# Gate and up products split by rows and columns, with two foldings each, and slot gates taken as a maximum on VectorE

## The chip, the cores and the metric

The kernel runs on one core of a Trainium2 chip, in one launch. The metric is the device time in microseconds (us). In the text PE is TensorE, DVE is VectorE, ACT is ScalarE, POOL is GpSimd and SP is SyncE, which here only starts transfers.

## The reference, cut to what matters

One layer of a streaming encoder over 256 tokens of width 2048: a projection, two groups of attention heads, an output projection, a layer norm, a hierarchical mixture of experts, a second layer norm. The change touches the mixture of experts alone:

```python
# xt: (256, 2048); 4 groups of 8 experts; each token has one group and two experts in it
gate = (one_hot(g_idx, 4)[:, :, None] * gate_e[:, None, :]).astype(x.dtype)
y = jnp.zeros_like(xt)
for gi in range(N_GROUPS):
    h = (jax.nn.silu(jnp.einsum('td,edf->tef', xt, w_gate[gi]))      # w_gate: (8, 2048, 512)
         * jnp.einsum('td,edf->tef', xt, w_up[gi]))                  # w_up:   (8, 2048, 512)
    y = y + jnp.einsum('tef,efd->td', h * gate[:, gi, :, None], w_down[gi])  # (8, 512, 2048)
```

Everything is 32-bit floating point. The three weights of the 32 experts are most of what the kernel reads.

## The kernel before, in words

Attention and routing come first (up to about 370 us); they are not touched, but for one small addition on DVE at their end. Then PE, DVE, ACT and POOL run a loop over the first 31 experts and, inside it, over blocks of 32 slots. An expert with more than 32 tokens has several blocks, so the number of blocks is read from memory. The last expert has a loop of its own, after the layer norm of what the other 31 gave.

**Weights.** Each expert has six halves of 2 MB: gate, up and down, two each. They go round nine places in SBUF (four ring tiles with two halves each, and `reg_v`). SP issues them in order. The load into a place waits until the half that was in it has been read by the last block of its expert: `sp.wait_ge(half_read[before_j], ends)` with the counters `gate_begun`, `gate_filled`, `up_begun`, `up_filled`, `y_begun`, `y_filled`. So SP runs up to nine halves, one and a half experts, ahead, and the last block of an expert with several blocks is the one that frees places.

**One block on PE**, in the order of its queue (line numbers of the kernel before):

- `gate_or_up` (L1640) for gate and then up. The stationary operand is 32 slots (128 rows by 32 columns), the moving operand 512 columns of a weight. Four products stand side by side in the array, one for each quarter q of a chunk of rows, and each quarter sums into its own 32 partitions of one PSUM bank. So the sum over the four quarters is still to be made.
- `scatter(0)` (L1623): the results of the block before go back to token order for the first 128 tokens, in banks 4 to 7; `sum_filled` tells DVE.
- `folded` for gate (L1630): four products of 128x128 with a matrix `fold` (128x32), which add the four quarters up and turn the result, so that hidden columns stand on partitions. `gateT_filled` tells ACT, which takes the exponential for silu.
- `select` (L1600): the tokens of the next block are gathered.
- `scatter(1)` (L1623), which needs banks 4 to 7 again and so waits for DVE's addition (`sum_added`, L1216).
- the transposes of `place` (L1683) and two products of it with a column of ones (L1686), which give each slot its gate; `place_turned` tells DVE.
- `folded` for up (L1630, `upT_filled`), `turn_selected` (L1606) and, after a wait for `placeT_ready` and `h_ready`, `down_product` (L1651).

**The same block on DVE**, also in order: the copy of the up bank to `gu` (L1212, after `up_filled`), the addition of the scattered rows (L1216, after `sum_filled`), three steps of silu (L1219, L1221, L1223), the slot gates (L1225) and the 0/1 matrix `placeT` (L1226), both after `place_turned`, the product with up (L1230, which gives `h_ready`), the normed gather for the next block (L1180, L1183), the second addition (L1234) and the low part of the block's result (L1237). ACT copies the gate bank to `gu` (L906).

Hidden column 4p + c of the weights has to end on partition p of chunk c, as the down weights are laid out in that way. Before, the two copies to `gu` did this regrouping: they read PSUM in order and wrote with a step of 128 elements.

## Time and profile before

| | |
|---|---|
| time, median of 3 runs | 1313.13 us (1310.98 to 1315.4) |
| time of the profiled execution | 1312.98 us |
| its span, first to last instruction | 1311.3 us |
| PE busy | 1092.1 us, 83% of the span |
| DVE busy | 581.1 us, 44% |
| ACT busy | 311.8 us, 24% |
| POOL busy | 168.0 us, 13% |
| DMA | 471.43 MB, mean 360 GB/s over the span |

The span is what the trace covers; 1.68 us of the profiled execution's time lie around it. Busy shares are means over stages that differ: in the first 370 us the core computes attention, afterwards it streams the experts' weights. Matmuls are pipelined and their ends are modelled, so one row's start to the next row's start tells more than a duration. Each 32-bit matmul of the program leaves two records in the trace: the 32 products of gate and up in a block are 64 records.

### The profile page before, as it was taken

The page shows a single profiled execution, that of the slowest core. Times are in us where ns is not written, and L with a number is a line of the kernel's source. Part 1 is how long each engine was busy: PE and PEld are TensorE (multiplying, and loading weights), DVE is VectorE, ACT ScalarE, POOL GpSimd, SP SyncE. Part 2 cuts the span into 40 slices and gives each one's busy share as a digit, 9 for nine tenths or more (in the row PEclk, how much of TensorE's full clock was granted, in tenths as well). Part 3 has the DMA queues.
Part 4 walks back from the last instruction along what each step waited for, and adds up shares of the span by engine and source line. Part 5 has one row for each costly group of instructions (what it writes and reads, how often), then busy time and mean ns, then how long its engine had stood idle before and what let it go on. Part 6 is the DMA issues. An engine that isn't in the chain of part 4 may idle for free.

```text
span 1311.3 us, 21523 instructions
## 1 busy us (share of the span) xinstructions
PE 1092.1 (83%) x8236; PEld 600.2 (46%) x8236; DVE 581.1 (44%) x820; ACT 311.8 (24%) x529; POOL 168.0 (13%) x391
## 2 busy tenths in 40 slices
PE   9999999999989776679877976797677776768986
PEld 8998889778844222223322432242222322223442
DVE  6544555665365243224433543252233424224565
ACT  5433476884151000001100100110000000001122
POOL 3000023331021010001100111010000101000110
PEclk9999999999989799888987999898888879888998
DMA  9755554547789999999999999999999999998796
GB/s 348 213 190 193 178 167 164 195 144 268 314 358 427 428 427 428 427 429 427 427 427 428 427 427 428 428 426 430 425 428 428 427 428 427 428 426 360 318 426 286
DMA packets 64299, 471.43 MB, mean 360 GB/s; under 512 B 9445, under 2 KB 9541, under 8 KB 39265
## 3 DMA queue, kind: packets, MB, share of 16 engines
q1 hardware_dynamic: 62432, 464.42, 86.4%
q0 software_dynamic: 1232, 4.31, 0.9%
q10 hardware_dynamic: 560, 1.59, 0.4%
q8 instruction: 61, 1.00, 0.3%
q14 instruction: 14, 0.11, 0.0%
HBM read 467.78 MB, written 2.41 MB: 359 GB/s over the span
## 4 chain that ended last, share of the span: by engine, by line
DMA 48%; PE 48%; ACT 2%; DVE 2%; issue 1%; ACTq 0%; POOL 0%; DVEq 0%; POOLq 0%
DMA ring<-in_w_up 29%; DMA ring<-in_w_gate 18%; PE ps L1640 10%; PE ps L1343 8%; PE ps L1345 7%; PE ps L1344 7%; PE ps L1651 4%; PE ps L1600 2%; PE ps L1630 2%; PE ps L1623 1%; PE ps L1388 1%; PE ps L1396 1%; PE ps L1606 1%; PE ps L1414 1%; PE ps L1506 0%
## 5 line engine op out<-in xcount | busy, mean ns | idle before, releaser
L1640 PE MATMUL ps<-ring,reg_q 128*32 128x512 f32 x2144 | 320.5, 734 | 176.5 <-DMA ring<-in_w_up 88.2
L1640 PEld LDWEIGHTS ps<-ring,reg_q 128*32 128x32 f32 x2144 | 76.8, 122 | 400.6 <-issue 241.0
L1212 DVE COPY reg_q<-ps 128x512 f32<-128x512 f32 x36 | 38.0, 1055 | 470.8 <-PE ps L1640 470.8
L978 DVE TENSOR_TENSOR ring_r<-ring,ring_r 128x2048 fp32r<-128x2048 f32 x50 | 114.8, 2309 | 40.8 <-ACT ring_r L764 40.5
L1343 PE MATMUL ps<-reg_t_r,ring_r 128*128 128x256 f32 x416 | 120.7, 290 | 0.8 <-DVE ring_r L1050 0.6
L1344 PE MATMUL ps<-reg_x_r,ring_r 128*128 128x256 f32 x416 | 117.5, 283 | 0.0
L1345 PE MATMUL ps<-reg_t_r,ring_r 128*128 128x256 f32 x416 | 117.5, 283 | 0.0
L1651 PE MATMUL ps<-ring,work 128*32 128x512 f32 x1008 | 115.8, 595 | 1.1
L764 ACT CAST ring_r<-ring 128x2048 fp32r<-128x2048 f32 x50 | 94.2, 1902 | 28.3 <-DMA ring<-in_w_in 28.3
L682 POOL COPY pick_gate<-work 128x2 f32 x36 | 6.7, 187 | 695.4 <-PE ps L1686 693.8
L906 ACT COPY reg_q<-ps 128x512 f32<-128x512 f32 x36 | 37.7, 1048 | 215.6 <-PE ps L1640 215.6
L908 ACT ACTIVATE work<-ps 128x128 f32<-128x128 f32 x36 | 10.0, 278 | 308.8 <-PE ps L1630 308.8
L1343 PEld LDWEIGHTS ps<-reg_t_r,ring_r 128*128 128x128 f32 x416 | 79.5, 191 | 5.9 <-issue 5.9
L1216 DVE TENSOR_TENSOR reg_x<-ps,reg_x 128x2048 f32<-128x2048 f32 x36 | 82.0, 2277 | 0.4
L1234 DVE TENSOR_TENSOR reg_x<-ps,reg_x 128x2048 f32<-128x2048 f32 x36 | 82.1, 2282 | 0.0
L1630 PEld LDWEIGHTS ps<-fold,reg_q 128*128 128x128 f32 x592 | 73.6, 195 | 16.5 <-issue 16.5
L1630 PE MATMUL ps<-fold,reg_q 128*128 128x32 f32 x592 | 80.9, 281 | 0.0
L1344 PEld LDWEIGHTS ps<-reg_x_r,ring_r 128*128 128x128 f32 x416 | 79.7, 191 | 0.0
L1345 PEld LDWEIGHTS ps<-reg_t_r,ring_r 128*128 128x128 f32 x416 | 79.5, 191 | 0.0
L1600 PE MATMUL ps<-reg_t,pick 128*32 128x512 f32 x608 | 76.6, 623 | 0.5 <-DVE blocks L1170 0.5
L913 ACT ACTIVATE reg_q_r<-ps,small 128x512 fp32r<-128x512 f32 x36 | 24.7, 687 | 212.5 <-PE ps L1651 212.5
L1651 PEld LDWEIGHTS ps<-ring,work 128*32 128x32 f32 x1008 | 34.4, 109 | 57.6 <-issue 55.1
(272 smaller groups left out, 1409.9 us busy)
## 6 DMA issues: line engine op xcount, KB each, us to landing
ring<-in_w_gate SPq DMA_DIRECT2D x64, 2048.0 KB, 37.3
ring<-in_w_down SPq DMA_DIRECT2D x54, 2048.0 KB, 40.5
ring<-in_w_up SPq DMA_DIRECT2D x53, 2048.0 KB, 40.3
ring<-in_w_in SPq DMA_DIRECT2D x35, 1024.0 KB, 5.2
reg_v<-in_w_up SPq DMA_DIRECT2D x11, 2048.0 KB, 40.2
reg_v<-in_w_down SPq DMA_DIRECT2D x10, 2048.0 KB, 41.9
ring<-in_w_out SPq DMA_DIRECT2D x16, 1024.0 KB, 5.1
reg_v<-ext_dram POOLq DMA_DIRECT2D x8, 512.0 KB, 6.2
```

Of the source, the lines that this page charges most:

```text
L764: a.copy(hi_part(i), raw_part(i)).then_inc(part_hi, 1)
L978: v.tensor_tensor(lo_part(i), raw_part(i), hi_part(i).bitcast(f32), ALU.subtract).then_inc(part_split, 1)
L1212: v.tensor_copy(gu_turned[:, 1], ps[:, 1, :].rearrange("p (m c) -> p m c", c=FC)).then_inc(up_sb, 1)
L1216: v.tensor_tensor(acc[:, 0, :], ps[:, 4:8, :].rearrange("p j f -> p (j f)"), acc[:, 0, :], ALU.add).then_inc(sum_added, 1)
L1234: v.tensor_tensor(acc[:, 1, :], ps[:, 4:8, :].rearrange("p j f -> p (j f)"), acc[:, 1, :], ALU.add).then_inc(sum_added, 1)
L1343: p.matmul(out_, fh, mh, start=first, stop=False)
L1344: p.matmul(out_, fh, ml, start=False, stop=False)
L1345: return p.matmul(out_, fl, mh, start=False, stop=last)
L1600: ins = p.matmul(ps[q * BLOCK:(q + 1) * BLOCK, 2, :], pick[:, t, :], x1p_by_step[:, q], start=t == 0, stop=t == TILES - 1)
L1630: ins = p.matmul(ps[:, bank, c * BLOCK:(c + 1) * BLOCK], gu[:, m, c * P:(c + 1) * P], fold[:, :], start=True, stop=True)
L1640: ins = p.matmul(ps[q * BLOCK:(q + 1) * BLOCK, m, :], xeT[:, 2 * h + c, q * BLOCK:(q + 1) * BLOCK], w[:, c * 4 + q, :], start=h == 0 and c ...
L1651: ins = p.matmul(ps[j * BLOCK:(j + 1) * BLOCK, 1, :], hT[:, 2 * h + c, :], wd[:, c, j * 512:(j + 1) * 512], start=h == 0 and c == 0, stop= ...
```

## The change

Four products still stand side by side in the array, but they are now two row quarters (k) by two column halves (f), each with 256 moving columns. Per half of a weight there are 16 products in place of 8, with the same number of columns in all, and each stationary piece of 32 slots is loaded twice as often. A PSUM bank now holds 256 columns with four kinds of partial sums. The folding matrix `fold_two` (128x64) adds two groups of partitions instead of four, so that there are two foldings of 64 columns in place of four of 32. The regrouping of hidden columns moves from the copies to the moving operand: of a row of a weight, half f takes elements 4m + 2f + d, first all m for d = 0, then all m for d = 1, so consecutive elements are four elements (16 bytes) apart. The copies to `gu` are 256 columns in order. `down_product` takes the chunks of `hT` in another order. The two products with ones go away; DVE takes a slot's gate as the maximum of the transposed `place`, over 256 columns (its entries are the gate or zero). `fold_two` is made by one addition on DVE ahead of the loop.

```diff
-        gu = reg_q[:, 1024:2048].rearrange("p (m f) -> p m f", m=2)
-        gu_turned = reg_q[:, 1024:2048].rearrange("p (u c m) -> p u m c", u=2, c=FC)
+        gu = reg_q[:, 1024:1536].rearrange("p (m f) -> p m f", m=2)
...
+        fold_two = ln_sums[:, :, :].rearrange("p w n -> p (w n)")[:, 0:2 * BLOCK]
...
-                    a.copy(gu_turned[:, 0], ps[:, 0, :].rearrange("p (m c) -> p m c", c=FC)).then_inc(gate_sb, 1)
+                    a.copy(gu[:, 0, :], ps[:, 0, 0:FE // 2]).then_inc(gate_sb, 1)
...
+            v.tensor_tensor(fold_two, ident[:, 0:2 * BLOCK], ident[:, 2 * BLOCK:], ALU.add).then_inc(fold_two_ready, 1)
             take_xe(1, 1)
...
-                    v.tensor_copy(gu_turned[:, 1], ps[:, 1, :].rearrange("p (m c) -> p m c", c=FC)).then_inc(up_sb, 1)
+                    v.tensor_copy(gu[:, 1, :], ps[:, 1, 0:FE // 2]).then_inc(up_sb, 1)
...
-                    v.tensor_copy(slot_gate, ps[:, 1, TILES * P:TILES * P + 1])
+                    v.tensor_reduce(slot_gate, ps[:, 1, 0:TILES * P], axis=AX, op=ALU.max)
...
-                for c in range(FC):
-                    ins = p.matmul(ps[:, bank, c * BLOCK:(c + 1) * BLOCK], gu[:, m, c * P:(c + 1) * P],
-                                   fold[:, :], start=True, stop=True)
+                for c in range(2):
+                    ins = p.matmul(ps[:, bank, c * 2 * BLOCK:(c + 1) * 2 * BLOCK], gu[:, m, c * P:(c + 1) * P],
+                                   fold_two, start=True, stop=True)
...
-                    for c in range(2):
-                        for q in range(QUARTERS):
-                            ins = p.matmul(ps[q * BLOCK:(q + 1) * BLOCK, m, :],
-                                           xeT[:, 2 * h + c, q * BLOCK:(q + 1) * BLOCK], w[:, c * 4 + q, :],
-                                           start=h == 0 and c == 0, stop=h == 1 and c == 1)
+                    for c in range(4):
+                        for k in range(2):
+                            for f in range(2):
+                                rows = slice((2 * k + f) * BLOCK, (2 * k + f + 1) * BLOCK)
+                                q = 2 * (c % 2) + k
+                                by_chunk = w[:, c // 2 * 4 + q, :].rearrange("p (m u d) -> p u d m", u=2, d=2)
+                                ins = p.matmul(ps[rows, m, 0:FE // 2].rearrange("p (d m) -> p d m", d=2),
+                                               xeT[:, 2 * h + c // 2, q * BLOCK:(q + 1) * BLOCK], by_chunk[:, f],
+                                               start=h == 0 and c == 0, stop=h == 1 and c == 3)
...
-                            ins = p.matmul(ps[j * BLOCK:(j + 1) * BLOCK, 1, :], hT[:, 2 * h + c, :],
+                            ins = p.matmul(ps[j * BLOCK:(j + 1) * BLOCK, 1, :], hT[:, 2 * c + h, :],
...
-                    for t in range(TILES):
-                        ins = p.matmul(ps[:, 1, TILES * P:TILES * P + 1], place[:, t, :, :].rearrange("p q n -> p (q n)"),
-                                       ones[:, 0:1], start=t == 0, stop=t == TILES - 1)
```

On PE, one block of the loop over the first 31 experts reads as follows before (`ps` is PSUM, `ring` the weights, `reg_q` holds `xeT`, `gu` and the results, `reg_t` the tokens):

```order
L1640 MATMUL ps<-ring,reg_q 32x512 x32
L1668 ISA
L1623 MATMUL ps<-reg_q_r,w_route_r 128x512 x8
L1630 MATMUL ps<-fold,reg_q 128x32 x4
L1673 REGISTER_ALU
L1600 MATMUL ps<-reg_t,pick 32x512 x8
L1675 REGISTER_ALU
L1623 MATMUL ps<-reg_q_r,w_route_r 128x512 x8
L1683 MATMUL ps<-ident,place 128x128 x2
L1686 MATMUL ps<-ones,place 128x1 x2
L1630 MATMUL ps<-fold,reg_q 128x32 x4
L1690 REGISTER_ALU
```

The same stretch of PE's queue after the change, where `ln_sums` is the tile that holds `fold_two`:

```order
L1646 MATMUL ps<-ring,reg_q 32x256 x64
L1675 ISA
L1625 MATMUL ps<-reg_q_r,w_route_r 128x512 x8
L1632 MATMUL ps<-ln_sums,reg_q 128x64 x2
L1680 REGISTER_ALU
L1602 MATMUL ps<-reg_t,pick 32x512 x8
L1682 REGISTER_ALU
L1625 MATMUL ps<-reg_q_r,w_route_r 128x512 x8
L1690 MATMUL ps<-ident,place 128x128 x2
L1632 MATMUL ps<-ln_sums,reg_q 128x64 x2
L1694 REGISTER_ALU
```

Nothing changes its place: the products double in number at half the columns, each folding is two products of 64 columns, and the products with `ones` are gone from between the transposes and the second folding.

On DVE, the part of the block from the copy of up to the product that gives `h_ready`, before (`small` holds the slot gates, `w_route_r` is `placeT`, `work` silu and `hT`):

```order
L1212 COPY reg_q<-ps 128x128x4
L1214 ISA
L1215 REGISTER_ALU
L1216 TENSOR_TENSOR reg_x<-ps,reg_x 128x2048
L1219 TENSOR_SCALAR work<-work 128x128
L1220 ISA
L1221 RECIPROCAL work<-work 128x128
L1222 REGISTER_ALU
L1223 TENSOR_TENSOR work<-ps,work 128x128
L1224 REGISTER_ALU
L1225 COPY small<-ps 128x1
L1226 TENSOR_SCALAR w_route_r<-ps 128x256
```

And after:

```order
L1214 COPY reg_q<-ps 128x256
L1216 ISA
L1217 REGISTER_ALU
L1218 TENSOR_TENSOR reg_x<-ps,reg_x 128x2048
L1221 TENSOR_SCALAR work<-work 128x128
L1222 ISA
L1223 RECIPROCAL work<-work 128x128
L1224 REGISTER_ALU
L1225 TENSOR_TENSOR work<-ps,work 128x128
L1226 REGISTER_ALU
L1227 TENSOR_REDUCE small<-ps 128x1
L1228 TENSOR_SCALAR w_route_r<-ps 128x256
```

The order is the same; the first copy is half as long and in order, and the copy of one column has become a reduction.

## Rows read from the trace of the kernel before

**Rows 1.** Stretches of 4 us: busy time by engine, PEclk (granted clock), DMA share, GB/s.

```profile
380.00:384.00 4.00, 4.00 (x32) 1.07 (x28) 0.00 (x0) 0.76 (x1) 1.75 (x5) 0.72 0.57 197
...
1200.00:1204.00 4.00, 4.00 (x43) 1.46 (x39) 2.32 (x2) 0.69 (x1) 0.43 (x2) 1.00 0.99 418
...
1212.00:1216.00 4.00, 3.97 (x38) 2.64 (x42) 3.06 (x7) 0.59 (x1) 1.76 (x3) 1.00 0.00 0
...
1224.00:1228.00 4.00, 4.00 (x41) 1.84 (x36) 2.65 (x2) 0.28 (x1) 0.00 (x0) 1.00 1.02 434
```

**Rows 2.** The page's chain that ended last, shares by engine.

```profile
DMA 48%; PE 48%; ACT 2%; DVE 2%; issue 1%; ACTq 0%; POOL 0%; DVEq 0%; POOLq 0%
```

**Rows 3.** Timeline of SP's queue: start, us, issue of weight halves.

```profile
380.57 0.35 SPq L530 DMA_DIRECT2D ring<-in_w_up  x1
...
1170.82 49.70 SPq L530 DMA_DIRECT2D ring<-in_w_up  x2
```

**Rows 4.** Timeline of PE: start, us, what [idle before <-releaser].

```profile
1188.26 3.37 PE L1640 MATMUL ps<-ring,reg_q 128*32 128x512 f32 x16 [2.03 <-DMA ring<-in_w_up]
...
1258.07 1.92 PE L1640 MATMUL ps<-ring,reg_q 128*32 128x512 f32 x16 [0.83 <-DMA ring<-in_w_up]
```

**Rows 5.** Timeline of PE through one block, start to start.

```profile
1201.38 3.64 PE L1640 MATMUL ps<-ring,reg_q 128*32 128x512 f32 x32
...
1208.38 0.74 PE L1623 MATMUL ps<-reg_q_r,w_route_r 32*128 32x512 f32 x8
...
1211.91 0.74 PE L1623 MATMUL ps<-reg_q_r,w_route_r 32*128 32x512 f32 x8
...
1212.86 0.50 PE L1686 MATMUL ps<-ones,place 128*128 128x1 f32 x4
1213.22 1.06 PE L1630 MATMUL ps<-fold,reg_q 128*128 128x32 f32 x8
1214.12 0.63 PE L1606 MATMUL ps<-ident,reg_q 128*128 128x128 f32 x4
1214.78 3.64 PE L1651 MATMUL ps<-ring,work 128*32 128x512 f32 x32
1218.21 3.64 PE L1640 MATMUL ps<-ring,reg_q 128*32 128x512 f32 x32
```

**Rows 6.** Timeline of DVE in the same block.

```profile
1208.51 1.06 DVE L1212 COPY reg_q<-ps 128x512 f32<-128x512 f32 x1 [5.33 <-PE ps L1640]
1209.41 2.28 DVE L1216 TENSOR_TENSOR reg_x<-ps,reg_x 128x2048 f32<-128x2048 f32 x1
1211.61 0.22 DVE L1219 TENSOR_SCALAR work<-work 128x128 f32<-128x128 f32 x1
...
1213.40 0.16 DVE L1225 COPY small<-ps 128x1 f32<-128x1 f32 x1 [0.27 <-PE ps L1686]
1213.48 0.41 DVE L1226 TENSOR_SCALAR w_route_r<-ps 128x256 fp32r<-128x256 f32 x1
1214.39 0.29 DVE L1230 TENSOR_TENSOR work<-ps,work 128x128 f32<-128x128 f32 x1 [0.50 <-PE ps L1630]
```

**Rows 7.** Timeline of the last expert's block, PE and ACT.

```profile
1296.18 1.08 PE L1630 MATMUL ps<-fold,reg_q 128*128 128x32 f32 x8
1296.31 0.59 ACT L944 COPY reg_q<-ps 128x512 f32<-128x512 f32 x1 [1.61 <-PE ps L1600]
...
1297.71 3.64 PE L1651 MATMUL ps<-ring,work 128*32 128x512 f32 x32
```

**Rows 8.** Lines by form: busy us, mean ns of one, idle before.

```profile
L906 ACT COPY reg_q<-ps 128x512 f32<-128x512 f32 x36 | 37.7, 1048 | 215.6 <-PE ps L1640 215.6
...
L910 ACT COPY reg_q<-ps 128x512 f32<-128x512 f32 x36 | 21.1, 586 | 60.6 <-PE ps L1600 60.6
```

**Rows 9.** Timeline of PE in the output projection.

```profile
357.49 0.40 PE L1344 MATMUL ps<-ring_r,reg_t_r 128*128 128x512 f32 x1
357.73 0.40 PE L1345 MATMUL ps<-ring_r,reg_t_r 128*128 128x512 f32 x1
```

More of the change, by code:

```diff
@@ L282, in build @@
         fold_ready = sem("fold_ready")
+        fold_two_ready = sem("fold_two_ready")
         xg_ready = sem("xg_ready")
@@ L936, in _ @@
                 act.wait_ge(gate_filled, n + 1)
-                a.copy(gu_turned[:, 0], ps[:, 0, :].rearrange("p (m c) -> p m c", c=FC)).then_inc(gate_sb, 1)
+                a.copy(gu[:, 0, :], ps[:, 0, 0:FE // 2]).then_inc(gate_sb, 1)
                 act.wait_ge(ye_split, n + 1)
@@ L1283, in _ @@
                 dve.wait_ge(up_filled, n + 1)
-                v.tensor_copy(gu_turned[:, 1], ps[:, 1, :].rearrange("p (m c) -> p m c", c=FC)).then_inc(up_sb, 1)
+                v.tensor_copy(gu[:, 1, :], ps[:, 1, 0:FE // 2]).then_inc(up_sb, 1)
                 dve.wait_ge(exp_ready, n + 1)
@@ L1654, in down_product @@
                     ins.then_inc(read, 1)
+            pe.wait_ge(fold_two_ready, 1)
             for e in range(EXPERTS - 1):
```

## The prediction

> **What bounds the kernel now.** I read the busy time in stretches of 4 us first, for the DMA share. Before the expert loop it is low; at 380 to 384 it is still 0.57; from there on it is at 1.0 in every stretch up to 1204 us, then it falls to zero at 1212 to 1216, and from 1224 it is full again [rows 1]. So the stream of expert weights is the bound for 820 us, and whatever PE, DVE or ACT save in a block there only makes them wait longer for the next half. The chain that ended last agrees: DMA and PE have 48% each [rows 2], and PE's part is attention, the start and the end of the stream, and the stretches in which several blocks follow each other without a wait.
>
> Three places can move the end. The first is the start of the stream: SP issues the tenth half at 380.57 us, when PE has read the first half of gate [rows 3]. The second is the hole at 1212. SP's queue shows why: two loads of up halves are merged into one row from 1170.82 to 1220.52, so SP stood for almost 50 us [rows 3]. Its next place is free only when the third and last block of expert 28 reads its first gate half; nine halves ahead are not enough for three blocks. That wait starts from a landing: PE gets the last up half of that expert from DMA at 1188.26 [rows 4], does the rest of the first block, all of the second, and the first quarter of the third block's products. This piece of 32 us is PE time, and after it the halves that are left come at full rate. The third place is the end: PE waits 0.83 us for the last up half of expert 30, at 1258.07 [rows 4], and from there the rest of the block, the layer norm and the last expert's block follow without a wait for DMA that matters.
>
> **The change part by part.** What a block costs where PE is the bound is the distance from 1201.38 to 1218.21, 16.83 us [rows 5]. Of that, gate and up take 7.0 us (1201.38 to 1208.38): 64 records, four at once.
>
> *The foldings.* Eight records of a folding take 0.90 us from 1213.22 to 1214.12 [rows 5], 0.11 us each, for 32 moving columns: the load of 128 stationary columns sets that. Half as many with 64 columns save 0.45 us, twice per block. *The products with ones* take from 1212.86 to 1213.22 [rows 5]; without them 0.36 us go. PE alone would save 0.45 + 0.45 + 0.36 = 1.26 us per block.
>
> *DVE then decides.* PE starts the down product at 1214.78 because `h_ready` comes at 1214.68, the end of L1230 [rows 5, 6]. The copy of up to `gu` is 1.06 us for 512 columns with a step; 256 columns from PSUM in order cost what L1226 shows for 256, 0.41 us [rows 6]. The saving of 0.65 us isn't paid out in full, as the addition L1216 behind it also waits for the scatter, whose records start at 1208.38 and end 0.74 us later [rows 5]; with 0.11 us from PE's end to DVE's start (second folding to L1230: 1214.28 to 1214.39) the addition starts at 1209.23 in place of 1209.41 [rows 6]. From its start to the end of the silu steps all stays: those ended 0.27 us ahead of 1213.40, so now at 1212.95. The wait of 0.27 us goes, since the transposes are through without the ones. The maximum over 256 columns of PSUM has no row; I take the 0.41 us of L1226, against 0.16 for the copied column. L1226 and L1230 follow, each starting about 0.08 us before the end of the one ahead, as L1226 does now: 1213.28, 1213.65, end at 1213.94. The wait of 0.50 us for the second folding goes too. `h_ready` moves from 1214.68 to 1213.94: **0.74 us per block**, not 1.26. PE would have been ready at 1213.8. The bounds: 1.26 us if DVE is faster than I think, and 0.33 us if the maximum costs double.
>
> *The products themselves.* Columns in all stay the same, loads of stationary operands double, and the moving operand steps by 16 bytes. No row shows PE reading with a step. The lower end is no cost: records of four at once use 7.0 us / 16 = 0.44 us for 512 columns, or 0.85 ns per column, while products in the rounded type take a column in about 0.47 ns (357.49 to 357.73) [rows 9]; 32-bit products read at about half the pace that a single stream reaches. The nearest row for the upper end is a copy with such a step: on ACT 1048 ns against 586 ns in order, about twice [rows 8]; that would be 7.0 us more per block. I take no cost, because a factor of two in reading is what the slow 32-bit pace can hide; but four streams at once read 4 / 0.85 = 4.7 columns per ns, more than any single one here, so this isn't safe, and it is the large risk of the change.
>
> The Trainium skill speaks against it: Advanced Engine Details and Errata, section SBUF Cachelines, says that SBUF has 16-byte cachelines, that at least two hits on one are needed to absorb the access latency, and that a different line at each access costs performance. ACT's rows agree with that; no run here shows it for PE. By that rule the time would be the second case's 1345 us instead of 1310.
>
> *Cover.* ACT's shorter copy of gate has nothing waiting for it: its folding comes after a scatter. The addition for `fold_two` is at most 0.22 us, as L1219 needs for twice the columns [rows 6]; it stands ahead of the first normed gather, and if nothing covers it, it shifts the stream's start and so everything. I take 0.1 us. SP's and POOL's instructions stay in number and order.
>
> **The sum.** Start: +0.1. From 1188.26 to the reissue at 1220.19: two block ends, 2 x 0.74 = 1.5. Expert 30's block after 1258.07: 0.74. The last block: its first folding saves 0.45; its second would too, but then the copy of the gathered rows (ending at 1296.90, moved by 0.45) is later than the folding, so 0.6 in all, with the down product at 1297.1 in place of 1297.71 [rows 7]. In total 1.5 + 0.74 + 0.6 - 0.1 = 2.7 us. The other blocks of the 36 in the loop wait for DMA at some point and pay nothing. The profiled execution took 1312.98 us, 0.15 under the median; so 1310.2, and against the median 1310.4: I say 1310.
>
> **The rivals.**
>
> *Twice as long products* (slower). Each costs 7.0 us per block more. At the start the clock is at its lower level in part (0.72 granted [rows 1]) and takes columns slowly anyway: nothing. From 1188.26 to 1220.19: a quarter, a whole and a quarter block of products, 1.5 x 7.0 = 10.5. From 1220.19 to 1258.07: three quarters, one block, three quarters, 2.5 x 7.0 = 17.5, less the 0.83 of waiting [rows 4] and two block ends of 0.74, so 15.2. Then a quarter and the last block, 8.8. With 34.5 - 2.7 the time is 1345. It decides early: only 2.75 of these blocks come without slack, so 1.0 us per block, products 15% longer, eats the gain. For it: the steps on ACT and DVE; four streams. Against: the slow pace of 32-bit products.
>
> *The four streams take turns*: products four times as long, 21 us more. A block then needs 16.83 - 0.74 + 21 = 37 us, over the 29.4 us in which six halves of 2.1 MB come at 428 GB/s, and PE bounds the loop: 380 for the start, 36 x 37 for the blocks, of which there are 36 [rows 8], and for the end the 53 us from 1258.07 to the span's end less most of a block, plus 21: about 1770 us.
>
> *The full PE saving*: DVE is no limit, 1.26 us per block and 0.9 in the last: 3 x 1.26 + 0.9 - 0.1 = 4.6, 1308.4.
>
> *Nothing to measure*: the maximum costs double, 0.33 per block, 3 x 0.33 + 0.5 = 1.5, or the products are some 10% longer: 1311 to 1314.
>
> **How the numbers follow.** The forecast has 0.50, the full saving 0.09, nothing to measure 0.11, twice as long 0.21, turns 0.09. About 0.3%, 3.9 us, is what a measurement of this kernel can tell from no change. The forecast's own range, 1308 to 1312, reaches over it a little: I count 0.11 of it as faster, 0.39 as the same. With the full saving, faster is 0.20; same is 0.39 + 0.07; slower is 0.04 of the nothing case, 0.21 and 0.09. The range goes from 1307, a bit under the full saving, to 1350 for the doubled products, and leaves out the turns.
>
> **What would show it.** Gate and up of one block with all halves there, start to start: 6.9 to 7.0 us if right, 14 or 28 if not. Foldings of 0.45 us, no L1686, a wait of PE for `h_ready` of some 0.2 us ahead of the down product, block distance 16.1 us. The maximum at 0.41 us. SP's long wait ending some 1.4 us earlier, at the same distance to the last up half. If the DMA share has holes in other places, around experts with two blocks, products have become longer. The prediction is wrong if the products cost more than a tenth more.

## The result, and the profile after

The changed kernel takes 1348.52 us (1347.11 to 1350.76, 4 runs), the kernel before 1314.17 beside it (4 runs): ratio 1.0265, 95% interval 1.0251 to 1.028. The forecast of 1310 was wrong in sign; the time lies in the range of 1307 to 1350, where the rival "twice as long products" gave 1345; the range went up so far for that rival alone. The profiled execution after has a span of 1346.7 us.

First the 4-us stretches of after (the columns are those of [rows 1]):

```profile
380.00:384.00 4.00, 4.00 (x43) 1.42 (x36) 0.00 (x0) 0.00 (x0) 1.73 (x6) 0.99 0.54 176
...
1212.00:1216.00 4.00, 4.00 (x44) 1.37 (x36) 0.00 (x0) 0.00 (x0) 0.00 (x0) 1.00 0.26 111
1224.00:1228.00 4.00, 4.00 (x43) 1.44 (x36) 2.94 (x3) 0.69 (x1) 1.27 (x5) 1.00 0.00 0
1232.00:1236.00 4.00, 4.00 (x44) 1.42 (x39) 0.00 (x0) 0.37 (x1) 0.00 (x0) 1.00 0.86 348
```

The hole in the DMA share is longer: in [rows 1] the stream is full again at 1224, here it is at zero then and comes back at 1232. PE is busy in all of them. The chain that ended last, by engine and by line, says the same against [rows 2]: PE has 57% in place of 48%, and the products (L1646) alone 25%.

```profile
PE 57%; DMA 31%; DVE 6%; issue 3%; ACT 2%; ACTq 0%; POOL 0%; DVEq 0%; SPq 0%; POOLq 0%
PE ps L1646 25%; DMA ring<-in_w_up 19%; DMA ring<-in_w_gate 12%; PE ps L1345 7%; PE ps L1347 7%; PE ps L1346 7%; PE ps L1657 6%; DVE work L1223 2%; DVE reg_x L1218 1%; PE ps L1625 1%; PE ps L1390 1%; PE ps L1398 1%; DVE w_route_r L1228 1%; PE ps L1416 1%; PE ps L1508 0%
```

SP's queue of after, the tenth half and the long wait [rows 3]:

```profile
380.98 0.35 SPq L531 DMA_DIRECT2D ring<-in_w_up  x1
...
1174.12 56.98 SPq L531 DMA_DIRECT2D ring<-in_w_up  x2
```

The start moved by 0.4 us only. The wait in the hole ends at 1231.10 in place of 1220.52. Then PE: the products with the last up half of expert 28 in its first block (the row that answers to 1188.26 in [rows 4]), and its second block, which answers to [rows 5]:

```profile
1190.49 3.81 PE L1646 MATMUL ps<-ring,reg_q 128*32 128x256 f32 x32 [0.98 <-DMA ring<-in_w_up]
...
1203.14 7.55 PE L1646 MATMUL ps<-ring,reg_q 128*32 128x256 f32 x64
1210.47 3.85 PE L1646 MATMUL ps<-reg_v,reg_q 128*32 128x256 f32 x32
1214.11 3.86 PE L1646 MATMUL ps<-ring,reg_q 128*32 128x256 f32 x32
1217.90 0.74 PE L1625 MATMUL ps<-reg_q_r,w_route_r 32*128 32x512 f32 x8
1218.57 0.66 PE L1632 MATMUL ps<-ln_sums,reg_q 128*128 128x64 f32 x4
1219.16 1.93 PE L1602 MATMUL ps<-reg_t,pick 128*32 128x512 f32 x16
...
1221.97 0.56 PE L1632 MATMUL ps<-ln_sums,reg_q 128*128 128x64 f32 x4
1222.37 0.61 PE L1608 MATMUL ps<-ident,reg_q 128*128 128x128 f32 x4
1223.38 3.64 PE L1657 MATMUL ps<-ring,work 128*32 128x512 f32 x32 [0.41 <-DVE w_route_r L1228]
1226.82 7.55 PE L1646 MATMUL ps<-ring,reg_q 128*32 128x256 f32 x64
```

Gate and up take 14.76 us (1203.14 to 1217.90) where they took 7.0: 128 records, four at once every 0.46 us for 256 columns, 1.8 ns per column against 0.85. From their end to the down product it is 5.48 us, against 6.40 in [rows 5]. So the block's end became shorter by 0.92 us and its products longer by 7.76. (A 32-bit product leaves two records; where this text or an expectation counts 64 or 128 per block, it counts records.) DVE in that block's end [rows 6]:

```profile
1218.03 0.43 DVE L1214 COPY reg_q<-ps 128x256 f32<-128x256 f32 x1 [13.08 <-PE ps L1646]
1218.69 2.29 DVE L1218 TENSOR_TENSOR reg_x<-ps,reg_x 128x2048 f32<-128x2048 f32 x1 [0.23 <-PE ps L1625]
...
1222.13 0.29 DVE L1225 TENSOR_TENSOR work<-ps,work 128x128 f32<-128x128 f32 x1
1222.34 0.41 DVE L1227 TENSOR_REDUCE small<-ps 128x1 f32<-128x256 f32 x1
1222.67 0.41 DVE L1228 TENSOR_SCALAR w_route_r<-ps 128x256 fp32r<-128x256 f32 x1
1223.01 0.28 DVE L1232 TENSOR_TENSOR work<-ps,work 128x128 f32<-128x128 f32 x1
```

And the last block on PE [rows 7]:

```profile
1312.21 7.57 PE L1646 MATMUL ps<-ring,reg_q 128*32 128x256 f32 x64 [2.43 <-ACT ring L928]
...
1333.14 3.64 PE L1657 MATMUL ps<-ring,work 128*32 128x512 f32 x32
```

The whole loss can be added up from such rows, in three pieces.

The first goes up to the end of SP's wait, 10.6 us (1220.52 to 1231.10). Of these, 2.2 lie ahead of the landing of expert 28's last up half (1188.26 and 1190.49), and the run with the columns in order, below, has 2.0 of them (1190.30) without the step. The piece behind the landing grew by 8.35 (32.26 to 40.61): 7.76 for the second block's products, 2.0 for the first quarter of the third's, 0.4 for the last quarter of the first's, less two block ends, 1.8. That last quarter cost so little because in the profile of before it ran at the lower clock, as the granted clock there shows (the third number from the end, 0.50):

```profile
1190.00:1191.00 1.00, 1.00 (x12) 0.16 (x4) 0.00 (x0) 0.00 (x0) 0.00 (x0) 0.50 1.04 442
```

The second goes from there to the first product of the last block, 63.4 us before (that product started at 1283.92) and 81.1 after: 17.7. These are two and three quarters of a block at 7.76, less 0.83 of waiting and three block ends of 0.92 (17.75).
The third goes from there to the last down product, 13.8 before and 20.9 after: 7.1. In sum that is 35.4, the difference of the spans (1311.3 and 1346.7).

### The profile page after: what moved, and what is told of

Read it like the earlier page. It is cut to its first block, busy times and chain, and to the rows that moved or that the text cites. A ratio compares the mean times of both kernels' runs of the same rounds, so it can differ in the third digit from the quotient of the medians.

```text
span 1346.7 us, 25380 instructions
## 1 busy us (share of the span) xinstructions
PE 1244.0 (92%) x10164; PEld 655.7 (49%) x10164; DVE 562.7 (42%) x821; ACT 287.1 (21%) x529; POOL 167.7 (12%) x391
## 4 chain that ended last, share of the span: by engine, by line
PE 57%; DMA 31%; DVE 6%; issue 3%; ACT 2%; ACTq 0%; POOL 0%; DVEq 0%; SPq 0%; POOLq 0%
PE ps L1646 25%; DMA ring<-in_w_up 19%; DMA ring<-in_w_gate 12%; PE ps L1345 7%; PE ps L1347 7%; PE ps L1346 7%; PE ps L1657 6%; DVE work L1223 2%; DVE reg_x L1218 1%; PE ps L1625 1%; PE ps L1390 1%; PE ps L1398 1%; DVE w_route_r L1228 1%; PE ps L1416 1%; PE ps L1508 0%
## 5 line engine op out<-in xcount | busy, mean ns | idle before, releaser
L1646 PE MATMUL ps<-ring,reg_q 128*32 128x256 f32 x4288 | 504.7, 634 | 61.0 <-DMA ring<-in_w_gate 33.8
L1646 PEld LDWEIGHTS ps<-ring,reg_q 128*32 128x32 f32 x4288 | 173.2, 127 | 382.6 <-issue 330.1
L1214 DVE COPY reg_q<-ps 128x256 f32<-128x256 f32 x36 | 15.3, 425 | 539.8 <-PE ps L1646 539.8
L1602 PE MATMUL ps<-reg_t,pick 128*32 128x512 f32 x608 | 73.1, 598 | 0.5 <-DVE blocks L1171 0.5
L907 ACT COPY reg_q<-ps 128x256 f32<-128x256 f32 x36 | 13.4, 373 | 272.4 <-PE ps L1646 272.4
L1345 PE MATMUL ps<-ring_r,reg_t_r 128*128 128x512 f32 (+1 forms) x160 | 59.7, 373 | 0.0
L1346 PE MATMUL ps<-ring_r,reg_t_r 128*128 128x512 f32 (+1 forms) x160 | 58.9, 368 | 0.0
```

The source lines that it names most:

```text
L1345: p.matmul(out_, fh, mh, start=first, stop=False)
L1346: p.matmul(out_, fh, ml, start=False, stop=False)
L1602: ins = p.matmul(ps[q * BLOCK:(q + 1) * BLOCK, 2, :], pick[:, t, :], x1p_by_step[:, q], start=t == 0, stop=t == TILES - 1)
L1646: ins = p.matmul(ps[rows, m, 0:FE // 2].rearrange("p (d m) -> p d m", d=2), xeT[:, 2 * h + c // 2, q * BLOCK:(q + 1) * BLOCK], by_chunk[:, f],
```

## Experiments

**Theory:** PE takes twice as long over a moving operand that is read with a step of 16 bytes. **Rival A:** the cause is twice as many products, each with its load of a stationary operand and 256 columns. **Rival B:** two of the four streams now read the same stretches of SBUF.

**The columns in order.** The changed kernel, without the step:

```diff
-by_chunk = w[:, c // 2 * 4 + q, :].rearrange("p (m u d) -> p u d m", u=2, d=2)
-p.matmul(ps[rows, m, 0:FE // 2].rearrange("p (d m) -> p d m", d=2), xeT[...], by_chunk[:, f], ...)
+p.matmul(ps[rows, m, 0:FE // 2], xeT[...], w[:, c // 2 * 4 + q, f * FE // 2:(f + 1) * FE // 2], ...)
-gu[:, m, c * P:(c + 1) * P]
+gu[:, m, :].rearrange("p (m d) -> p d m", d=2)[:, c]
+down_halves = w_down.rearrange("l g e (h p c) n -> (l g e) h p (c n)", h=2, p=P)
```

> The changed kernel, with gate's and up's moving columns in order: half f of a product's columns is 256f to 256f+255, without a step. Hidden columns are then split otherwise, so the two halves of the down weights are loaded as rows 256f+2m and 256f+2m+1 on partition m (16 KB per partition in one piece as before), and the foldings' stationary operand reads gu with a step of two columns. All products, foldings, copies and the maximum stay in number and size. Theory (the step of 16 bytes makes PE's reading of the moving operand last): products of one block 7.0 us as before, four at once every 0.21 us in place of 0.456, and with a block end shorter by the 0.92 us measured after, 1314.2 - 3 x 0.92 - 0.6 = about 1311 us (1309 to 1312). Rival A (twice as many products, each with its load of a stationary operand and only 256 columns): products stay at about 14.7 us, 1348 us. Rival B (two of the four streams read the same stretches of SBUF and get in each other's way): 7.0 us here too; the run with the step alone tells it from the theory.

Measured: 1314.84 us (12 runs) against 1313.5 (29 runs), ratio 1.0009, interval 1.0 to 1.0017. PE in the second block of expert 28:

```profile
1201.82 3.64 PE L1647 MATMUL ps<-ring,reg_q 128*32 128x256 f32 x64
...
1208.84 0.74 PE L1627 MATMUL ps<-reg_q_r,w_route_r 32*128 32x512 f32 x8
...
1214.33 3.64 PE L1659 MATMUL ps<-ring,work 128*32 128x512 f32 x32 [0.38 <-DVE w_route_r L1230]
1217.76 3.66 PE L1647 MATMUL ps<-ring,reg_q 128*32 128x256 f32 x64
```

The products are back at 7.02 us, with the same 128 records and loads. Rival A falls. The block end is 5.49 us and the block's distance 15.94 (16.83 in [rows 5]), yet the time is not shorter than before. The theory said 1311: a second question, taken up below.

**The step alone,** in the kernel before:

```diff
-p.matmul(ps[q * BLOCK:(q + 1) * BLOCK, m, :], xeT[...], w[:, c * 4 + q, :], ...)
+by_chunk = w[:, c * 4 + q, :].rearrange("p (m c) -> p c m", c=FC)
+p.matmul(ps[q * BLOCK:(q + 1) * BLOCK, m, :].rearrange("p (c m) -> p c m", c=FC), xeT[...], by_chunk, ...)
-v.tensor_copy(gu_turned[:, 1], ps[:, 1, :].rearrange("p (m c) -> p m c", c=FC))
+v.tensor_copy(gu[:, 1, :], ps[:, 1, :])
```

> The kernel before with the step alone: 64 products of 512 columns per block in four row quarters, as before, but the moving operand is read with a step of four columns (16 bytes), so that the columns come out in the order of the four chunks, and gate and up are copied to gu in order. Foldings, products with ones and the slot gates are those of before. Theory (step): about 14.7 us of products per block, and the time near the changed kernel's: its 1348.5 plus three block ends longer by some 0.4 us, so 1349 to 1352. Rival A (number of products): 7.0 us, and 1312 to 1314. Rival B (two streams on the same stretches): here the four streams read four different stretches, so 7.0 us as well, 1312 to 1314.

Measured: 1355.51 us (4 runs), ratio 1.0316, interval 1.0301 to 1.0331. PE in the block of which the next scatter starts at 1220.64:

```profile
1206.00 7.51 PE L1641 MATMUL ps<-ring,reg_q 128*32 128x512 f32 x32
...
1220.64 0.74 PE L1623 MATMUL ps<-reg_q_r,w_route_r 32*128 32x512 f32 x8
```

14.64 us with the old number of products and four streams on four different stretches. The step alone does it; B falls too. The time is 3.5 us above the range expected, 1349 to 1352. The profile shows why. Behind the landing of expert 28's last up half five block ends are longer by 0.9 us each, where three by 0.4 were counted. And this landing comes at 1192.45, 2.0 us later than in the changed kernel, as the stream has two more holes, at 734 to 738 and at 854 to 860 us. Of the second:

```profile
856.00:860.00 4.00, 4.00 (x20) 0.71 (x16) 0.60 (x1) 0.00 (x0) 0.00 (x0) 1.00 0.33 78
```

The DMA share there is 0.33, and 1.01 in the kernel before and 1.03 in the changed one.

**Two reads in the same 16 bytes.** Once the moving operand takes neighbouring pairs of every four columns, once every second column:

```diff
+pairs = w[:, c // 2 * 4 + q, :].rearrange("p (m u d) -> p u m d", u=2, d=2)        # pairs[:, f]
+by_chunk = w[:, ..., f * FE // 2:(f + 1) * FE // 2].rearrange("p (m d) -> p d m", d=2)   # step of two
```

> The changed kernel, where each stream reads two neighbouring columns (8 bytes) of every four: the same 256 columns of each half, in the order of the rows, so each 16 bytes are touched by two reads that follow each other and not by one. PSUM takes them in that order, and the foldings' stationary operand reads gu with a step of two columns. Work and weights' loads are those of the changed kernel. Theory in its narrow form (what counts is how many reads in a row fall into the same 16 bytes, two being enough): products 7.0 us, 1309 to 1312. Theory in its wide form (what counts is how many 16-byte pieces a stream touches, here 128 for 256 columns against 64 in order): between, some 10 to 14.7 us, 1325 to 1348. Rival A (number of products): 14.7 us, 1348. Rival B (two streams on the same stretches): 14.7 us, 1348, since the two halves still share all stretches.

> The kernel with the columns in order, but each product reads its 256 neighbouring columns as 128 even ones and then 128 odd ones: a step of 8 bytes, so that two reads in a row fall into the same 16 bytes, and PSUM takes the chunks in the order in which the foldings read them. Theory in its narrow form (two reads in a row of the same 16 bytes are enough): 7.0 to 7.3 us of products per block, as with the neighbouring pairs, and 1313 to 1316 us. Theory in its wide form (any step costs, or each 16-byte piece that is fetched twice counts): 10 to 14.7 us, 1330 to 1350.

Measured: 1315.12 us (11 runs; 1.001, interval 1.0 to 1.0019) for the pairs, above the 1309 to 1312 expected, as the columns in order are, and 1316.77 (10 runs; 1.0023, interval 1.0014 to 1.0033) for the step of two, a little over what was expected. First and last row of one block's products and the scatter behind them, pairs and then step of two:

```profile
1201.79 3.88 PE L1646 MATMUL ps<-ring,reg_q 128*32 128x256 f32 x64
...
1209.23 0.74 PE L1625 MATMUL ps<-reg_q_r,w_route_r 32*128 32x512 f32 x8
```

```profile
1200.51 3.81 PE L1648 MATMUL ps<-ring,reg_q 128*32 128x256 f32 x64
...
1207.88 0.73 PE L1627 MATMUL ps<-reg_q_r,w_route_r 32*128 32x512 f32 x8
```

7.44 and 7.37 us: 5 to 6% over the order, not twice. The narrow form holds but for this remainder: two reads in a row in the same 16 bytes are nearly enough, though the pairs touch all 16-byte pieces of the 512 columns as the changed kernel does.

**One stream at a time.** The loops over c and over the four row groups change places, in the changed kernel and in the one with the columns in order:

```diff
-for c in range(4):
-    for k in range(2):
-        for f in range(2):
+for k in range(2):
+    for f in range(2):
+        for c in range(4):
```

> The changed kernel with the step of 16 bytes, but the products ordered so that the four of one row group follow each other, and the four streams run one after the other in place of side by side. Theory E (the limit is one place that all streams share: four streams take a new 16 bytes every 1.78 / 4 = 0.45 ns, so a stream alone isn't held up): a product of 256 columns takes no longer than 32-bit products without a step do alone, about 0.22 us, so 28 us per block, and about 1770 us as worked out for streams that take turns. Theory F (each stream waits for its own reads, 1.78 ns for each): 0.456 us per product, 58 us per block and some 2850 us.

> The kernel with the columns in order, streams one after the other as in the run with the step, where 128 products took 30.8 us, 0.24 us each. Theory E (a stream alone isn't held up by the step): nearly the same here, 28 to 30.8 us per block and 1780 to 1873 us. Theory F': if a stream alone without a step is much faster, some 15 to 20 us per block, then the step costs a lone stream something too.

Measured, one execution each: 1873.09 us with the step, 1359.71 in order. From PE's time line, one block's products of the first; of the second the first row of them and the scatter behind them:

```profile
1011.44 30.80 PE L1646 MATMUL ps<-ring,reg_q 128*32 128x256 f32 x128
```

```profile
1210.05 7.50 PE L1647 MATMUL ps<-ring,reg_q 128*32 128x256 f32 x61
...
1225.27 0.74 PE L1627 MATMUL ps<-reg_q_r,w_route_r 32*128 32x512 f32 x8
```

Start to start (the scatter behind the first row comes at 1042.17) that is 30.73 and 15.22 us. Theory E came near with its number for the first run (28 us, 1770) and is refuted by the second: a lone stream pays twice too (0.94 against 0.46 ns per column). Theory F had the time of a lone stream wrong. So the step isn't a contest between streams: it doubles whatever the reading takes, one stream or four.

**The slot gates alone,** in the kernel before:

```diff
-for t in range(TILES):
-    ins = p.matmul(ps[:, 1, TILES * P:TILES * P + 1], place[:, t, :, :]..., ones[:, 0:1], ...)
-v.tensor_copy(slot_gate, ps[:, 1, TILES * P:TILES * P + 1])
+v.tensor_reduce(slot_gate, ps[:, 1, 0:TILES * P], axis=AX, op=ALU.max)
```

> The kernel before with only the slot gates changed: no products with ones, and VectorE takes the maximum over the 256 columns of the transposed places. Products and foldings are those of before. From the changed kernel's rows the maximum takes 0.41 us in place of 0.16, and 0.36 us go on PE: the end of the silu steps no longer waits 0.27 us, the maximum ends where the copied column did, and the wait of 0.50 us for the second folding shrinks by 0.36. So 0.3 to 0.4 us per block end, three of which count: 1313 us, within what can be told from no change (1312 to 1314.5). The rivals to the theory on the products say the same; a time above 1316 would say that a part of the loss comes from the maximum.

Measured: 1314.75 us (11 runs), ratio 1.0009, interval 1.0 to 1.0017; expected were 1312 to 1314.5. No part of the large loss is here. But in its profile the layer norm began 2.2 us earlier, and the end of the span gained 0.2.

**Where the shorter block ends went.** In these profiles there are two places where PE's products run at the lower clock behind a wait. The kernel in order:

```profile
1257.97 3.29 PE L1647 MATMUL ps<-ring,reg_q 128*32 128x256 f32 x32 [2.88 <-DMA ring<-in_w_up]
```

```profile
1284.73 5.28 PE L1647 MATMUL ps<-ring,reg_q 128*32 128x256 f32 x64 [2.46 <-ACT ring L930]
```

The first are the products with expert 30's last up half, in [rows 4] after 0.83 us of waiting and in 1.92 us; the second are those of the last block after the layer norm, 3.64 us before. At the first place the wait has become longer; at the second it has not (2.46 against 2.43 us), and why the clock fell there in this execution and not in that of before stays open. Two places, so two edits. The first shortens the wait after the layer norm:

```diff
-            pe.wait_ge(shift_taken, OUT_UNITS)
+            pe.wait_ge(shift_taken, 1)
...
                 gate_or_up(e, 0, gate_begun, gate_filled)
+                pe.wait_ge(shift_taken, OUT_UNITS)
```

> The kernel with the columns in order, and one wait of PE ahead of the last expert's block made shorter: its first gate products write one PSUM bank, so they wait for the first of ACT's four copies there (1 x 0.51 us) and not for all four (2.06 us); the wait for all four stands behind the gate products. In the run without this, PE stood idle 2.5 us until 1284.73 us and then ran the gate products at the lower clock, 5.28 us in place of 3.64 before. Theory C (what the shorter block ends win is given back where PE waits and its clock falls): with 0.5 us of waiting the clock stays up, so besides the 1.9 us of the wait some 1.3 us come back, and the time is 1311 to 1311.7, at or under that of the kernel before with the same edit. Rival D (the win is lost in the stream or elsewhere ahead of the layer norm): only the 1.9 us, 1312.9 us, over that of the kernel before with the same edit by the 1.3 us measured without it.

> The kernel before with the same shorter wait ahead of the last expert's block alone: PE starts its gate products after the first of ACT's four copies. From the rows of before: 1283.92 becomes about 1282.05, and nothing behind it waits for another engine up to the down product, so 1.9 us less: 1311.6 us (1311 to 1312.5). In the profile of before the gate products ran at full clock after the wait of 2.4 us (3.64 us), so here the clock gives nothing back by that profile; if the clock falls there in some executions, the median gains up to 0.8 us more.

> The kernel before with the short wait ahead of the last block and the slot gates by VectorE's maximum alone. Without the short wait this change of the slot gates read 1314.75 against 1313.5; its profile showed the block ends shorter, the layer norm 2.2 us earlier, and then the last block's gate products at the lower clock after a wait of PE: 5.14 us in place of 3.64. Theory C for this place: with the short wait the clock stays up, so at least the 1.5 us come back beyond the wait: 1310 to 1311, at or under the 1311.0 of the kernel before with the short wait. Rival (the maximum itself costs about 1 us somewhere): 1312.3.

Measured: in order 1313.34 us (11 runs; 0.9997, interval 0.9987 to 1.0008), the kernel before 1310.97 (11 runs; 0.9981, 0.9972 to 0.999), with the slot gates by the maximum 1310.18 (12 runs; 0.9977, 0.9968 to 0.9987). At this place the profiles show the clock up: the last block's first products take 3.66 us in order (5.28 without the edit) and 3.64 with the maximum (5.14), behind waits of 0.99 and 0.96. The maximum no longer reads worse than the kernel it is compared with, as theory C said, though the intervals overlap. For the columns in order theory C's time of 1311 to 1311.7 was missed, and rival D's 1312.9 is nearer: the time fell by 1.5 us only, and it stays 2.4 us over the kernel before with the same edit (both were timed against the same runs). What is left there lies ahead of the layer norm, at the first of the two places and before it; the same products after this edit:

```profile
1259.02 3.55 PE L1647 MATMUL ps<-ring,reg_q 128*32 128x256 f32 x32 [3.07 <-DMA ring<-in_w_up]
```

So the second edit fills that wait with products into a PSUM bank that nobody reads then (5 groups of four, then 2):

```diff
+if e == EXPERTS - 2 and m == 1 and h == 1:
+    for _ in range(5):
+        for q in range(QUARTERS):
+            p.matmul(ps[rows, 3, :]..., ident[:, rows], many, start=True, stop=True)
```

> The kernel with the columns in order and the short wait ahead of the last block, and besides 20 filling products of 512 columns (five times four at once, some 2.1 us, into a PSUM bank that nobody reads then) ahead of PE's wait for the last up half of expert 30. Theory G (what the shorter block saves there is given back by the clock: PE waited 3.07 us for that half, and the 32 products behind it then took 3.55 us; in the kernel before it waited 0.83 us and 16 products of twice the columns took 1.92): the wait shrinks to some 0.9 us, the 32 products take 1.9 us, and the time falls by 1.6 us from 1313.3 to 1311.7, near the kernel before with the same short wait (1311.0). Rival (the clock there costs nothing in the end, as the down product waits for its last half anyway): no change, 1313.3. If the filling is longer than the wait, it adds what it is over.

> As the kernel with filling products, but with two groups of four in place of five: a 32-bit product leaves two records and takes four at once 0.85 us, so the first filling took 4.27 us, ran past the landing and ate what it won (the 32 products behind it took 1.94 us in place of 3.55). Two groups are 1.7 us, which leaves a wait of some 1.3 us. Theory G: the 32 products stay at 1.9 us and the time falls by up to 1.6 us, 1311.7 to 1312.3 against 1313.3. Rival: the win is taken by a later landing (the last down half of the last expert held the end in the run before), and the time stays at 1313.

Measured: 1313.14 us (12 runs; 0.9993, interval 0.9984 to 1.0003) with five, no gain that the interval shows: the filling was twice as long as planned, ran 4.3 us and past the landing. With two 1311.94 (11 runs; 0.999, interval 0.9981 to 0.9999): 1.4 us less than without by the medians, 0.9 us by the ratios, whose intervals overlap, so that the time alone would not prove it; the profile does for the place. PE, with the row of the last down half of that block, and the granted clock there (1260 to 1262), against the clock of the kernel in order without either edit at 1258 to 1260:

```profile
1260.53 1.93 PE L1656 MATMUL ps<-ring,reg_q 128*32 128x256 f32 x32 [1.27 <-DMA ring<-in_w_up]
...
1270.29 1.92 PE L1668 MATMUL ps<-ring,work 128*32 128x512 f32 x16 [0.49 <-DMA ring<-in_w_down]
```

```profile
1260.00:1262.00 2.00, 1.47 (x28) 0.94 (x32) 0.00 (x0) 0.00 (x0) 0.00 (x0) 1.00 1.02 434
```

```profile
1258.00:1260.00 2.00, 2.00 (x20) 0.96 (x24) 0.00 (x0) 0.00 (x0) 0.00 (x0) 0.50 0.98 418
```

Granted 1.00 against 0.50: 2.4 and 1.2 GHz. Theory G holds for the clock: the 32 products take 1.86 us start to start, 3.48 without the filling. Of these 1.6 us the landing of the last down half takes 0.7, as its rival said: PE waits for it at 1270.29. From the landing of the up half to the scatter behind the block 12.64 us are left, against 13.58 without the filling, a gain of 0.9.

**More instructions.** By the ratios (0.999 and 0.9981, with intervals that overlap) 1.2 us remain to the kernel before with the short wait. By the profiles they lie ahead of that landing: from the first product behind it (1257.15, 1259.02, 1260.53) to the end of the span there are 52.15 us for the kernel before with the short wait, 52.68 in order with it and 51.87 filled less. The kernels with twice the products fetch more instructions; here packets, MB and share of the instruction queue, the kernel before with the short wait, then in order:

```profile
q8 instruction: 61, 1.00, 0.3%
```

```profile
q8 instruction: 74, 1.21, 0.4%
```

I measured the stream by the time from the issue of the tenth half to the point where 80% of the 16-KB packets of queue 1, the weights' queue, have ended (from the trace's packet records, one profile each; for the kernel before 1093.27 - 380.57 = 712.70):

```
few instructions:  before 712.70, max alone 712.63, short wait 712.64, short wait and max 712.41
twice the products: after 714.15, in order 714.42, pairs 713.68, step of two 713.75,
                    in order with the short wait 713.73, filled 713.71, filled less 713.87
```

The step alone, with few instructions, has 718.71: there the two holes named above are in it.

Two kernels add instructions alone to the kernel before with the short wait, 128 and 40 tiny products per expert in experts 2 to 25:

```diff
+if 2 <= e < 26:
+    for j in range(128):
+        p.matmul(ps[rows, 3, 256:257], fold[:, :], ident[:, 0:1], start=True, stop=True)
```

> The kernel before with the short wait ahead of the last block, and 128 more products of one column behind the blocks of experts 2 to 25 each, into columns that nobody reads: some 4.6 us of PE per expert, where PE waits for the stream anyway, and 6144 more instructions with their weight loads. Theory H (more instructions are fetched over the DMA engines and hold up the stream of weights): the kernels with twice the products show 74 packets of instructions (1.21 MB) in place of 61 (1.00 MB) and need 713.7 to 714.4 us from the tenth half's issue to the point where 80% of the large packets have ended, against 712.6 to 712.8; so here, with 1.6 times as many more instructions, some 0.33 MB more and a stream later by 1.6 us or so: 1312.6 us against 1311.0. Rival (the stream's 1 us is chance or has another cause): 1311.0, and the stream at 712.8.

> As the kernel with more instructions, but with 40 and not 128 more products of one column per expert, which makes 3840 more instructions with the weight loads, as many as the doubled products add (3857), and some 1.5 us of PE per expert outside the path. Theory H (the fetch of instructions holds up the stream): 73 to 75 packets of instructions, the stream from the tenth half's issue to 80% of the large packets at 713.7 in place of 712.8 us, and the time 0.9 to 1.2 us above the 1311.0 without them. Rival: the stream at 712.8 us and 1311.0.

Measured: 1336.15 us (5 runs; 1.018, interval 1.0163 to 1.0197) and 1315.31 (11 runs; 1.0013, interval 1.0004 to 1.0022). The first is too much of it, with 1.79 MB of instructions and not the 1.33 that were meant. PE stands idle in the added products with nothing in the profile that it waits for ("issue"), which I read as waiting for instructions; 12% of the chain that ended last is such time, 1% without them, and the stream gets holes at 734 to 742 and 860 to 876 us:

```profile
524.84 1.77 PE L1700 MATMUL ps<-ident,fold 128*32 128x1 f32 x128 [3.15 <-issue]
530.76 0.27 PE L1700 MATMUL ps<-ident,fold 128*32 128x1 f32 x3 [4.15 <-issue]
```

The second shows 76 packets (1.25 MB) and a stream of 713.97 us, with 712.64 without them: theory H's 1 us, a little more. Its time rose by 4.2 us (1.0013 against 0.9981), not by that; in its one profile, which with 1319.06 us is well above the median, the first block of expert 28 ran at the lower clock and took 4.4 us longer (16.1 us from the products with the last up half, 1192.80, to the next block's, 1208.89; 11.7 without the instructions). Whether that is so in most executions is open. The extra bytes are 0.25 MB, 0.6 us at 428 GB/s; what the rest of the 1.3 us is stays open too.

The lowest median of the study, 1310.18 us, is that of the kernel before with the short wait and the maximum; from the short wait alone (1310.97) the intervals do not tell it.

## Why the prediction was wrong, step by step

*What bounds the kernel* was read rightly: the start, the hole and the end decide. The sum of the rival "twice as long products" came near, 31.8 us more against 34.4 by the medians, in part by luck. With its block ends taken off it had 10.5 - 1.5 = 9.0 for the hole: 8.35 were measured behind the landing, as a quarter ran at the lower clock before, and 2.2 came ahead of it, for which it had no term. From there to the last block's first product it had 15.2 + 1.75 - 0.74 = 16.2 (17.7 measured), and for the last block 7.0 - 0.6 = 6.4 (7.1): there only the size per block was off.

*The products themselves* is the step that failed: "I take no cost, because a factor of two in reading is what the slow 32-bit pace can hide". It hides nothing: 7.76 us per block were lost (7.0 at the upper bound). That the upper bound came so near is in part luck. The copies of [rows 8] aren't "a copy with such a step": ACT reads PSUM in order there and writes with a step of 128 elements, 512 bytes, while PE reads with a step of 16 bytes; common to both is only that each access falls into another 16 bytes. The lower bound compared paces of different product types, which tells nothing of the reading. A wide bound with the large price on one side was set aside by an argument with no row behind it.

The rule cited from the Trainium skill, Advanced Engine Details and Errata, section SBUF Cachelines (16 bytes a line, two hits wanted on each), agrees with the runs: one hit per line 14.76 us, two hits 7.37 and 7.44, four 7.02.

*The start* costs nothing, as said: 380.98 against 380.57. The row of the first block's products in after is striking, as the clock was granted at 0.50 for its first 2.9 us, until 380, and at 1.00 behind:

```profile
377.08 14.77 PE L1646 MATMUL ps<-ring,reg_q 128*32 128x256 f32 x128 [2.96 <-DVE reg_q L1184]
```

14.77 us there and 14.76 at full clock. Counted in stretches of 1 us, at 0.50 and at 1.00, PE works on as many records at either level:

```profile
378.00:379.00 1.00, 1.00 (x16) 0.47 (x12) 0.64 (x4) 1.00 (x1) 0.06 (x1) 0.50 0.48 156
384.00:385.00 1.00, 1.00 (x16) 0.43 (x12) 0.00 (x0) 0.34 (x1) 0.18 (x1) 1.00 0.82 344
```

In the kernel before, in the same two stretches, it is 8 records at 0.50 and 16 at 1.00. So in this one place the pace with the step did not follow the engine's clock.

*The foldings* became shorter by 0.42 and 0.50 us (1.01 to 0.59, 0.90 to 0.40), 0.92 in all against the 0.90 said; the products with ones are gone. *DVE* decides as said: the maximum takes 0.41 us, and PE waits 0.41 us for DVE ahead of the down product, where 0.2 was said. The block's end gained 0.92 us where 0.74 was said: the addition starts 0.79 us after the scatter's first record and not 0.85, the maximum starts 0.08 us ahead of the end of the silu steps and not at it, and the two operations behind it follow 0.04 us closer. The distance of 16.1 us came out as 15.94 in the run with the columns in order.

*The sum* of -2.7 us would have failed without the step too: the run in order reads 1.0009. Three things were missing in it.

First, twice the products means more instructions, and these come over the engines that bring the weights: some 1 us of the stream in the runs above. In the run in order the last up half of expert 28 comes at 1190.30 in place of 1188.26, and SP's wait ends at 1220.08 in place of 1220.52: of the 2.5 us that were won between the two, the later landing took 2.0.

Second, a block that ends sooner waits longer for the same landing, and PE's clock falls meanwhile: some 1.4 us at expert 30's up half (3.29 us for products that take 1.9 at full clock).

Third, expert 30's block end is hardly worth anything. In the kernel before, the weights of the second half of its down product (PEld, the weight load) waited for this landing:

```profile
1267.90 0.29 PEld L1651 LDWEIGHTS ps<-ring,work 128*32 128x32 f32 x8 [0.56 <-DMA ring<-in_w_down]
```

That is 1267.90. PE started that down product at 1266.32 and came to its second half at about 1268.03, as 16 such records take 1.71 us start to start (1248.45 to 1250.16, in the block before). So of the "0.74" there no more than 0.13 us could be had before the landing holds the end; I had stopped at the last up half.

## What to carry to other kernels

For 32-bit products, give TensorE's moving operand at least two reads in a row in the same 16 bytes of SBUF; where a layout wants a step of 16, move the permutation to a DMA address or a small stationary operand, as the run with the columns in order did. Where the trace has no row for an access pattern on one engine, a measured price of a stepped access elsewhere deserves more weight than an argument on pace, and an edit that has the step alone, like the one above, settles it. And in a kernel bound by a stream, a shorter compute block pays only where no landing stands behind it; count the instructions it adds and what the clock does in the longer wait.

## What the runs showed of the hardware that I had not expected

The price of the step is a factor: 2.1 for four streams side by side (14.76 to 7.02 us), 2.0 for one (30.73 to 15.22), and in the one place where the lower clock fell into such products, for 2.9 us, it did not raise it. Four streams side by side are only 2.2 times as fast as one (15.22 to 7.02). The fetch of instructions shows in the stream of weights: 15 packets more (0.25 MB) alone make it 1.3 us longer in 713, in one profile each, and with 1.79 MB PE stood 3 to 4 us at a time with nothing else to wait for in the profile.
